# A Strassen feed-forward on one core: tile stores queued behind the block loads, half of the fourth combination in place, and another order of the opening

### Which function is being tuned?

```python
def conv_ffn(h, w_in, conv_w, conv_b, w_out, pad):
    T = h.shape[1]
    u = h @ w_in
    up = jnp.concatenate([pad.astype(u.dtype), u], axis=1)
    c = conv_b + sum(up[:, j:j + T] * conv_w[j] for j in range(CONV_W))
    g, val = jnp.split(c, 2, axis=-1)
    y = (jax.nn.silu(g) * val) @ w_out
    return y, up[:, up.shape[1] - (CONV_W - 1):]
```

### What was edited?

In the pairs, the store of the gated tile is issued after the load of A22 instead of before it; before the first pair it is issued after the load of A12, and in the last pair after the loads of the first gated tiles. Of the fourth combination, k = 0 and 1 still go over DRAM; k = 2 and 3 are written by ScalarE and VectorE straight into `h_hi` and `h_lo`, once the eight plain products that read these columns are done. The first loads of A11 and A21 are issued before the stores of the fourth combination, A22 between them. GpSimd makes the combination k = 3 after S3 and A11's low part of pair 0. ScalarE and VectorE do the opening's steps in another order. The filter step on VectorE is cut into `padded` (the pads and the tail columns) and `tapped` (the two other taps), which `filtered` calls one after the other; in the opening other work stands between them. The places for k = 0 and 1 and the semaphore counts follow.

```diff
...
         ffr = place(U0 + 2192 + 2192, [P, T + 2])
-        t4_words = [(U0 + 4384, U0 + 4768), (S0 + 3072 + 1536 + 1152, S0 + 3072 + 1152), (U0 + 4384, U0 + 4768),
-                    (N0 + 2048 + 384, N0 + 2048)]
+        t4_words = [(S0 + 3072 + 1536 + 1152, S0 + 3072 + 1152), (U0 + 4384, U0 + 4768), (U0 + 5152, None), (N0 + 2048 + 384, None)]
         t4_raw = [place(low, [P, 384]) for low, high in t4_words]
-        t4_lo = [place(low, [P, 384], F32R) for low, high in t4_words]
-        t4_hi = [place(high, [P, 384], F32R) for low, high in t4_words]
+        t4_lo = [place(low, [P, 384], F32R) for low, high in t4_words[:2]] + [h_lo[:, k, 384:768] for k in (2, 3)]
+        t4_hi = [place(high, [P, 384], F32R) for low, high in t4_words[:2]] + [h_hi[:, k, 384:768] for k in (2, 3)]
         parts = [[hn[0], hn[1], hn[2], hn[3]], [hn[4], hn_late[0], hn_late[1], hn_late[2]]]
...
                         columns_chunk(c0 + 2 * kt + half, 0, 0, w_ffn_in[l], P * kt + DFF * half)
-                for k in range(4):
+                def store_fourth(k):
+
...
                 load_block("A21", 0)
-                sp.wait_ge(comb_hn, COMB_HN + 8 * (l + 1))
+                store_fourth(0)
+                sp.wait_ge(comb_hn, COMB_HN + 8 * l + 7)
                 load_block("A22", 0)
-                store_tile(0)
+                store_fourth(1)
                 sp.wait_ge(gemm_done, g0 + 8)
...
                     sp.wait_ge(stored, before + 32 * (l + 1))
-                sp.dma_start(h_hi[:, 0:4, 384:768].bitcast(F32), t4h_dram).then_inc(t4_loaded, 16)
-                sp.dma_start(h_lo[:, 0:4, 384:768].bitcast(F32), t4l_dram).then_inc(t4_loaded, 16)
+                sp.dma_start(h_hi[:, 0:2, 384:768].bitcast(F32), t4h_dram).then_inc(t4_loaded, 16)
+                sp.dma_start(h_lo[:, 0:2, 384:768].bitcast(F32), t4l_dram).then_inc(t4_loaded, 16)
                 sp.wait_ge(chunk_done, c0 + 4)
                 load_block("A12", 0)
+                store_tile(0)
                 for n in range(PAIRS):
...
                         load_block("A21", n + 1)
-                        store_tile(n + 1)
                         sp.wait_ge(blk_done, BLK_DONE + done + 4)
                         load_block("A22", n + 1)
+                        store_tile(n + 1)
                         sp.wait_ge(blk_done, BLK_DONE + done + 7)
...
                         down_chunk(0, 0)
-                        store_tile(n + 1)
                         sp.wait_ge(blk_done, BLK_DONE + done + 4)
...
                         load_tiles(0)
+                        store_tile(n + 1)
                         sp.wait_ge(blk_done, BLK_DONE + done + 6)
...
                 if k == 3:
-                    stored, before = comb_stored[1]
+                    stored, before = comb_stored[0]
                     pool.wait_ge(stored, before + 32 * (l + 1))
...
                 block_rest("A11", 1)
+                if n == 0:
+                    combine(l, 3)
                 pool.wait_ge(blk_loaded["A22"], BLK_LOADED + 16 * (m + 1))
...
                     pool.wait_ge(blk_done, BLK_DONE + 8 * (m - 1) + 5)
+                else:
+                    pool.wait_ge(comb_made, COMB_MADE + 12 * (l + 1))
                 pool.tensor_tensor(S["S2"][2], S["A22"][2], S["S3"][2], ALU.subtract).then_inc(s_made, 1)
...
                 split(c0 + 3, ffn=l)
-                for k in range(1, 4):
-                    combine(l, k)
+                combine(l, 1)
+                combine(l, 2)
                 for n in range(PAIRS):
...
                         act.activation(t_hi[t][:, k, :], t_raw[t][:, k, :], ACT.Copy).then_inc(comb_high, 1)
-                    act.wait_ge(comb_hn, COMB_HN + 8 * l + (3, 5, 7, 8)[k])
-                    act.activation(t4_hi[k], t4_raw[k], ACT.Copy).then_inc(comb_high, 1)
+
+                def fourth_high(k):
+
+                    act.wait_ge(comb_hn, COMB_HN + 8 * l + FOURTH[k])
+                    if k >= 2:
+                        act.wait_ge(gemm_done, g0 + 8)
+                    act.activation(t4_hi[k], t4_raw[k], ACT.Copy).then_inc(fourth_made, 1)
 
...
                     else:
-                        stored, before = comb_stored[0]
+                        stored, before = comb_stored[1]
                         act.wait_ge(stored, before + 32 * (l + 1))
-                        stored, before = comb_stored[2]
-                        act.wait_ge(stored, before + 32 * (l + 1))
+                        act.wait_ge(comb_low, COMB_LOW + 16 * (l + 1))
                     act.activation(sig, cg, ACT.Sigmoid).then_inc(sig_done, 1)
...
                     if n == 0:
-                        stored, before = comb_stored[3]
-                        act.wait_ge(stored, before + 32 * (l + 1))
+                        act.wait_ge(comb_low, COMB_LOW + 16 * (l + 1))
                     act.wait_ge(part_done, PART_DONE + 2 * m + 1)
...
                 kept(1, 1)
-                act.wait_ge(chunk_done, c0 + 1)
                 weights_high(c0 + 2, 0)
...
                 weights_high(c0 + 3, 0)
+                kept(1, 2)
                 combined_high(0)
-                kept(1, 2)
+                fourth_high(0)
                 kept(2, 0)
-                first_tap(u0 + 1, 0, 1)
                 combined_high(1)
                 kept(2, 1)
+                fourth_high(1)
                 kept(2, 2)
                 combined_high(2)
-                kept(3, 0)
-                combined_high(3)
-                kept(3, 1)
+                first_tap(u0 + 1, 0, 1)
                 loaded_high("A11", 0)
...
                 made_high("S3", 0, 1)
+                combined_high(3)
+                kept(3, 0)
+                loaded_high("A22", 0)
+                kept(3, 1)
+                fourth_high(2)
+                fourth_high(3)
+                made_high("S2", 0, 2)
+                kept(3, 2)
+                made_high("S1", 0, 3)
                 sigmoid(0, u0 + 1)
-                loaded_high("A22", 0)
-                kept(3, 2)
-                made_high("S2", 0, 2)
                 first_copied(0)
-                made_high("S1", 0, 3)
                 first_tap(u0 + 2, 1, 0)
...
                     dve.wait_ge(comb_made, COMB_MADE + 12 * l + 3 * k + 3)
-                    if k == 2:
-                        stored, before = comb_stored[0]
-                        dve.wait_ge(stored, before + 32 * (l + 1))
                     dve.tensor_tensor(t4_raw[k], parts[k % 2][2], t_raw[1][:, k, :], ALU.subtract).then_inc(comb_hn, 1)
...
 
-                    done = 16 * l + 4 * k
+                    done = 12 * l + 3 * k
                     for i, t in enumerate((0, 2, 1)):
...
                                           ALU.subtract).then_inc(comb_low, 1)
-                    dve.wait_ge(comb_high, COMB_HIGH + done + 4)
+                    dve.wait_ge(fourth_made, FOURTH_MADE + 4 * l + k + 1)
                     dve.tensor_tensor(t4_lo[k], t4_raw[k], t4_hi[k].bitcast(F32), ALU.subtract).then_inc(comb_low, 1)
...
 
-                def filtered(unit, t, kind, ready, sums=0):
-
-                    ub, dst = ubuf[kind], (cg, cv)[kind]
+                def padded(unit, t, kind, ready, sums=0):
+
+                    ub = ubuf[kind]
                     n = t + NFF * kind
...
-
-                    def col(a):
-                        return cw[:, n + a:n + a + 1]
-
...
                 combined_parts(0)
+                padded(u0, 0, 0, 5)
                 combined_parts(1)
-                filtered(u0, 0, 0, 5)
+                tapped(u0, 0, 0)
                 combined_fourth(0)
...
                 combined_low(0)
-                filtered(u0 + 1, 0, 1, 6)
                 combined_fourth(1)
+                padded(u0 + 1, 0, 1, 6)
                 combined_parts(3)
+                combined_fourth(2)
+                tapped(u0 + 1, 0, 1)
                 combined_low(1)
-                combined_fourth(2)
+                combined_fourth(3)
                 combined_low(2)
-                combined_fourth(3)
                 combined_low(3)
```

More of the change, by code:

```diff
@@ L50 @@
 F_ADDS = 6
+FOURTH = (3, 5, 7, 8)
 F_CHUNKS, F_JOBS = 4 + 4 * 5 + 2, 8 + 4 * 5 * 5 + 22
@@ L388, in program @@
         ff_dram = nc.dram_tensor("ff_dram", [P, NFF, T], F32, kind="Internal").ap()
-        t4h_dram = nc.dram_tensor("t4_high_dram", [P, 4, 384], F32, kind="Internal").ap()
-        t4l_dram = nc.dram_tensor("t4_low_dram", [P, 4, 384], F32, kind="Internal").ap()
+        t4h_dram = nc.dram_tensor("t4_high_dram", [P, 2, 384], F32, kind="Internal").ap()
+        t4l_dram = nc.dram_tensor("t4_low_dram", [P, 2, 384], F32, kind="Internal").ap()
         oh_dram = nc.dram_tensor("out_high_dram", [P, KT, T], F32, kind="Internal").ap()
@@ L459, in program @@
         comb_low, COMB_LOW = again(first_added, 9)
-        comb_stored = [again(consts_loaded, 96), again(rel_copied, 1), again(qkv_first[1], 16), again(qkv_first[2], 16)]
```

(11 more changed lines are left out.)

### What did one profiled run look like?

One profiled execution on the slowest core, in us unless ns is written; L12 is line 12 of the kernel. 1 busy time (PEld: TensorE's weight loads), 2 busy tenths in 40 slices (PEclk: granted clock), 3 DMA queues, 4 the chain that ended last, 5 costly groups with the idle time before them and its releaser, 6 DMA issues. The chain is left out here.

```text
span 3321.2 us, 47554 instructions
## 1 busy us (share of the span) xinstructions
PE 3024.7 (91%) x18469; PEld 2905.4 (87%) x18469; DVE 2152.7 (65%) x3217; ACT 1317.2 (40%) x2678; POOL 1570.7 (47%) x975
## 2 busy tenths in 40 slices
PE   7999999896999998999987999999798889899998
PEld 6888888896999988999976888889798888899997
DVE  6666666256778877334776777754777878743475
ACT  4555555233333333112340666642333333311243
POOL 2222122225778774222334777752587778522231
PEclk8999999898999999999998999999899999999999
DMA  5222223212222224211104112321212222332111
GB/s 111 68 74 68 69 63 124 66 32 80 62 72 63 63 69 146 99 58 60 38 24 125 36 52 57 102 72 39 75 61 63 65 68 62 122 106 85 59 40 60
DMA packets 284366, 237.37 MB, mean 71 GB/s; under 512 B 29988, under 2 KB 266228, under 8 KB 284148
## 3 DMA queue, kind: packets, MB, share of 16 engines
q1 hardware_dynamic: 269336, 220.43, 22.5%
q10 hardware_dynamic: 14812, 13.97, 1.3%
HBM read 170.20 MB, written 64.16 MB: 71 GB/s over the span
## 5 line engine op out<-in xcount | busy, mean ns | idle before, releaser
L1152 PE MATMUL ps<-t,t 128*128 128x384 f32 (+1 forms) x4760 | 1614.1, 339 | 177.5 <-ACT t L2132 85.4
L1154 PE MATMUL ps<-t,t 128*128 128x384 f32 (+1 forms) x4760 | 1579.3, 332 | 0.0
L1153 PE MATMUL ps<-t,t 128*128 128x384 f32 (+1 forms) x4760 | 1578.8, 332 | 0.0
L1152 PEld LDWEIGHTS ps<-t,t 128*128 128x128 f32 x4760 | 914.5, 192 | 219.7 <-POOL t L938 116.6
L1153 PEld LDWEIGHTS ps<-t,t 128*128 128x128 f32 x4760 | 915.7, 192 | 1.0 <-issue 0.2
L1154 PEld LDWEIGHTS ps<-t,t 128*128 128x128 f32 x4760 | 914.2, 192 | 0.0
L938 POOL TENSOR_TENSOR t<-t,t 128x512 fp32r<-128x512 f32 x280 | 553.1, 1998 | 9.4
L894 POOL TENSOR_TENSOR t<-t,t 128x1024 fp32r<-128x1024 f32 x101 | 252.7, 2502 | 489.5 <-ACT t L1805 486.1
L2035 ACT ACTIVATE t<-t 128x512 fp32r<-128x512 f32 x320 | 193.7, 623 | 320.6 <-DMA t<-in_w_ffn_in 253.0
L2680 DVE SCALAR_TENSOR_TENSOR t<-t,t,t 128x1090 f32<-128x1090 f32 x88 | 178.9, 2033 | 199.7 <-ACT t L2031 195.2
L2742 DVE TENSOR_TENSOR t<-t,ps 128x384 f32<-128x384 f32 (+1 forms) x240 | 126.4, 531 | 279.6 <-PE ps L1154 279.6
(11 more groups left out here) (192 smaller groups left out, 4049.3 us busy)
## 6 DMA issues: line engine op xcount, KB each, us to landing
t<-in_w_ffn_in SPq DMA_DIRECT2D x160, 256.0 KB, 2.9
ff_dram<-t SPq DMA_DIRECT2D x44, 544.0 KB
t<-ff_dram SPq DMA_DIRECT2D x44, 544.0 KB, 6.4
t<-in_w_ffn_out SPq DMA_DIRECT2D x44, 512.0 KB, 3.5
t<-in_w_qkv_a SPq DMA_DIRECT2D x24, 512.0 KB, 4.0
t<-in_w_ple_gate SPq DMA_DIRECT2D x16, 512.0 KB, 3.9
out<-t SPq DMA_DIRECT2D x32, 192.0 KB, 2.1
t<-in_w_o_a SPq DMA_DIRECT2D x8, 512.0 KB, 4.1
```

Source lines behind the costliest of these rows:

```text
L1152: pe.matmul(out, a_hi, b_hi, start=start, stop=False, skip_group_check=True)
L1153: pe.matmul(out, a_hi, b_lo, start=False, stop=False, skip_group_check=True)
L1154: return pe.matmul(out, a_lo, b_hi, start=False, stop=stop, skip_group_check=True)
```

### How fast was the old version?

| what | value |
|---|---|
| median of 3 runs | 3314.47 us (3314.1 to 3318.29) |
| profiled execution, its own time | 3322.99 us |
| its span | 3321.2 us |
| PE busy | 3024.7 us (91%) |
| DVE, POOL, ACT busy | 2152.7, 1570.7, 1317.2 us |
| mean granted TensorE clock | 0.964 |
| median time from issue to landing, loads of w_ffn_in | 2.9 us |

### What was expected?

The prediction took TensorE, by its products and waits, to set the end; 78 us from the pairs and 30 us from the openings made 108 us off 3314.5 us, giving 3206 us, with a range of 3175 to 3243 us.

### Faster or slower?

New time over old: 0.9547, so faster.

The kernel after takes 3164.39 us (median of 4 runs, 3164.14 to 3167.27) against 3314.5 us, 150.1 us less: a ratio of 0.9547, 95% interval 0.953 to 0.9563. The profiled executions differ a little more, by 158.5 us of span (3321.2 to 3162.7 us). Predicted were 3206 us, 108 us off, and a range of 3175 to 3243 us: the right side, but the time lies 11 us under the range.

A forecast was written before the change was run, and what follows sets the result against it.

The forecast's parts named there:

- which wait goes, and why: In the pairs: the A22 load goes out some 5.4 us earlier, so TensorE's 85.4 us wait for PSUM bank 0's copy goes.
- the price of the pairs: In the pairs, the gain from the vanished bank 0 wait: 78 of its 85.4 us over 35 pairs.
- VectorE give back 7 us: In the pairs: VectorE's loop falls to about 21.5 us, so close that some gain is given back, leaving 78 of 85.4 us.
- The opening: Before each layer's first pair: earlier A11 and A21 loads and shrinking waits save 15 us a layer, 30 us in all.
- The wait for the first block's split: In the openings: this wait, 20.4 us in both layers together, goes as the first loads no longer stand behind stores.
- turn into a wait for VectorE: In the opening: VectorE makes two gated tiles before pair 0's sums, so much gain becomes waiting; 15 us a layer kept.
- the wait for a bank shrinks: In the opening: TensorE's wait for a bank shrinks, as does that for the fourth combination's reload; no separate size given.
- The start of the down projection: Before the down projection: an earlier reload of the first gated tiles, given no size in the sum and left to the range.
- The feared way to be slower: VectorE and GpSimd stretch VectorE's loop to 24.8 us and the opening adds 4 us a layer: 3323 us; slower by over 0.2%: 0.02.

### Why was the prediction right in direction and 42 us short?

**The main cause: one store stood ahead of a load and closed a loop.** Moving the store of the gated tile behind the load of A22, and nothing else, took the kernel from 3319.4 to 3200.6 us; putting only this store back into the kernel after gave 3285.7 us. Both moved it in 19 of a layer's 20 pairs. Before, the load queue waited for VectorE's gated tile, though A22's slot had long been free: in the pair that starts at 1019.94 us its products ended near 1031.75 us, and the load went out at 1037.12. On the load hung ScalarE's rounding and, behind that in ScalarE's order, the convolution's first tap; on the tap VectorE's filter and gate; on the gate the next store. That loop took 24.8 to 25.0 us a pair. With the store behind the load, the load goes out as soon as the slot is free (in the kernel after at 1036.53 us, 3.4 us ahead of the store), and the pair takes 21.6 us. TensorE is busy all that time.

**Right: which wait goes, and why.** The prediction followed the wait for the copy out of PSUM bank 0 back to the load queue, forecast that the copy would be done 0.6 us before the pair's products end, and that the wait goes: 85.4 us became 0.7 us, and in the pair looked at the copy was done 1.9 us before it was needed.

**Wrong, the step that made the miss: the price of the pairs.** The prediction took 78 us, the wait's 85.4 us less something given back; the pairs gave 118.8 us. The term was mis-sized, in two parts.

- A wait row counts only the time in which TensorE stands still, but before the change its products took longer, too. Over 18 periods of each layer TensorE was busy 410.2 and 407.7 us before, and 388.7 and 388.5 us after, for the same products. So the 118.8 us are 78.1 us less standing still and 40.7 us less busy time. Most of the second part is the clock: after some of the waits matmuls started 0.32 us apart instead of 0.17 us (1.2 GHz instead of 2.4 GHz), and the granted clock over these periods was 0.96 and 0.97, against 1.00 after. By these figures the clock took some 31 us (an estimate: 0.04 of 446 us and 0.03 of 450 us). The slow stretches also made the wait row smaller: they took up time that would have been waiting, as the wait after such a pair was often only 1.4 us long. The right price is the difference of periods, 24.8 or 25.0 us less 21.6 us at the full rate, 3.2 to 3.4 us over 36 periods. The prediction read one pair whose products ran at the full rate (21.95 us, with 2.88 us of wait) and then took the wait row's mean of 2.4 us. The 2.88 us over 36 periods would have given 104 us.
- It let VectorE give back 7 us, as its loop was reckoned at 21.5 us beside TensorE's 22.0 us. Nothing was given back: in 200 us of the pairs TensorE was busy 200.0 us. VectorE is now busy 86%. That the forecast of 78 us equals the 78.1 us less standing still is chance, as the deduction was made for VectorE.

The slow clock was no cause of its own, though. The kernel before with 16 spare matmuls in each pair's idle time ran its products at the full rate (granted clock 1.00 in the stretch where it had been 0.97) and took 3324.4 us against 3319.4 us, at a period of 25.0 us: the clock's loss had lain within the loop and cost nothing, and to win it back alone wins nothing. The Trainium skill, page "TensorE: Matmul & The Clock Gate", section "HAM oscillation — how this bites in real kernels", tells of a kernel in which waits for loads slow the clock again at every tile, and counts the slow stretch as extra time. The trace agrees that such waits can slow the clock (0.32 us a matmul after a wait of 2.88 us), though not after every one; here the extra time was not on the path, by the ratio of 1.001, and the measurement decides.

**The opening: 30 us forecast, 22.4 us by the trace.** From one product of the opening to the first pair's copy out of bank 0, with 276 matmuls between, the two layers took 79.2 and 77.2 us before and 67.0 us each after. The wait for the first block's split (20.4 us in both layers together) is gone, as forecast, and so is the wait for the reload of the fourth combination (9.7 us). The forecast that much of this would turn into a wait for VectorE, which has two gated tiles to make, was right in kind: there are new waits of 4.0 us a layer for the last low part of the combinations and of 3.5 us a layer for the low part of A12. Wrong was that the wait for a bank shrinks: it was 12.2 us before and 14.3 us after. With the first weight loads put back behind the stores of the fourth combination, the kernel took 18 to 22 us more than the kernel after, and the openings kept 3.4 of their 22.4 us. So most of the opening's gain needs the loads' new place.

**The start of the down projection, left out of the sum.** In the queue the last pair's store no longer stands ahead of the reload of the first gated tiles. TensorE's wait for their low part fell from 15.2 to 3.7 us (with the pairs' store moved alone it was still 11.9 us), and the stretches around it were shorter by 16.0 us together (8.3 us in the last pairs, from the 19th copy out of bank 0 to the 20th in both layers; 4.3 us behind the first layer's last copy, up to the second opening; 3.4 us behind the second layer's, up to the end). No run moved the last pair's store by itself. The prediction named this gain and left it to the range. So the opening's 30 us came near what stayed off with the pairs' store put back (34 to 36 us) partly by luck: that sum holds both, one of them forecast too high and the other at nothing. Pairs, openings and these stretches, with 1.3 us ahead of the first opening, are the 158.5 us by which the span is shorter.

**The feared way to be slower did not come.** VectorE and GpSimd were to stretch each other until the loop took 24.8 us again. They are pressed closer (VectorE from 159 to 173 us busy in 200 us, GpSimd from 157 to 169 us), yet for one pair they are busy for less time than before (VectorE 18.5 us, was 19.7 us; GpSimd 18.2 us, was 19.4 us), and the period is TensorE's.

### What carries over to other kernels?

In a queue that issues in order, ask of every transfer that waits for a result what stands behind it, and whether that could go already; a store whose data comes late belongs behind the loads whose room is free. The Trainium skill, page "Perfetto Trace Analysis", section "DMA Optimizations", says that it may make sense to give inputs one DMA-capable engine and outputs another; here it was enough to change places within one queue, and a second queue was not tried. Price a wait that recurs by the period with it less the busiest engine's own work at its full rate, not by the wait row: that row lacks what the engine lost in being slow afterwards. It is the most that can be won, if no other loop sets the next period. And before you hope for the clock, see whether the engine sets the period at all; 16 spare matmuls in each gap told it here.

### What did the runs show of the hardware that was not expected?

- 608 matmuls of 128x384 more, 16 in each gap, left the time within 0.1% and took the granted clock in the pairs from 0.97 to 1.00.
- The same wait was followed by a slow clock in one pair and not in another. In the kernel before, after 2.88 us of standing still, matmuls came 0.32 us apart from the fifth on (granted clock 0.50 from 1045.7 to 1048.9 us, which is 1.2 GHz), and 0.15 us apart again (these have 320 columns) some 4 us after the restart, as shown below. After the next wait, of 1.36 us, and after one of 2.99 us at 1094.53 us, they came 0.17 us apart from the second on:

```profile
1045.36 0.41 PE L1152 MATMUL ps<-t,t 128*128 128x384 f32 x1
1045.57 0.52 PE L1153 MATMUL ps<-t,t 128*128 128x384 f32 x1
1045.89 0.52 PE L1154 MATMUL ps<-t,t 128*128 128x384 f32 x1
...
1048.92 0.31 PE L1152 MATMUL ps<-t,t 128*128 128x320 f32 x1
1049.07 0.31 PE L1153 MATMUL ps<-t,t 128*128 128x320 f32 x1
```

- Pressing VectorE and GpSimd together did not lengthen their work as a whole: it fell by 1.2 and 1.3 us a pair. Single groups moved both ways. In the pairs (821 to 1190 us) GpSimd's low parts of 128x512 fell from 2.00 to 1.71 us in the mean and VectorE's low part of A12 from 1.78 to 0.87 us, while VectorE's second tap grew from 2.11 to 2.32 us. The groups before, and then after (line, engine, shapes, count, busy us, mean ns, idle before):

```profile
L938 POOL TENSOR_TENSOR t<-t,t 128x512 fp32r<-128x512 f32 x104 | 205.6, 2000 | 3.5
L2708 DVE TENSOR_TENSOR t<-t,t 128x512 fp32r<-128x512 f32 x15 | 26.8, 1784 | 0.0
L2680 DVE SCALAR_TENSOR_TENSOR t<-t,t,t 128x1090 f32<-128x1090 f32 x30 | 63.4, 2112 | 69.8 <-ACT t L2031 68.0
```

```profile
L943 POOL TENSOR_TENSOR t<-t,t 128x512 fp32r<-128x512 f32 x120 | 203.2, 1712 | 8.9 <-ACT t L2049 4.9
L2730 DVE TENSOR_TENSOR t<-t,t 128x512 fp32r<-128x512 f32 x17 | 14.9, 874 | 0.0
L2698 DVE SCALAR_TENSOR_TENSOR t<-t,t,t 128x1090 f32<-128x1090 f32 x34 | 78.8, 2317 | 39.8 <-ACT t L2045 39.6
```
